# Scaled input ahead of three norms, a projection moved into the last retention head, and shorter spreads, in a two-block kernel

**Profile.** How to read it: one execution, slowest core, us unless ns; L and a number is a source line. 1 busy time by engine, 2 the same in 40 slices (tenths; PEclk the granted TensorE clock), 3 DMA queues, 4 the chain that set the end, 5 groups by cost and what they waited for, 6 DMA issues and landing times.

```text
span 1738.9 us, 21252 instructions
## 1 busy us (share of the span) xinstructions
PE 1659.4 (95%) x7260; PEld 1338.0 (77%) x7260; DVE 880.2 (51%) x1317; ACT 583.0 (34%) x779; POOL 740.4 (43%) x342
## 2 busy tenths in 40 slices
PE   6999899899899999999999999999999899999997
PEld 4785577777777888888878888788887688888886
DVE  7899887878667333333375271451734511111114
ACT  4424343244524322222243342333424432222233
POOL 4699132454244444444444233233322344444442
PEclk9999899999999999999999999999999899999998
DMA  7542265375365555555442222222211223222221
GB/s 296 182 172 82 73 215 190 122 248 200 109 231 201 195 197 184 194 200 181 169 169 78 86 83 93 69 77 80 84 59 61 73 96 102 92 96 98 96 76 58
DMA packets 65293, 233.37 MB, mean 134 GB/s; under 512 B 7248, under 2 KB 7248, under 8 KB 64976
## 3 DMA queue, kind: packets, MB, share of 16 engines
q1 hardware_dynamic: 65232, 232.56, 38.8%
HBM read 230.43 MB, written 2.10 MB: 134 GB/s over the span
## 4 chain that ended last, share of the span: by engine, by line
issue 62%; POOL 32%; DVE 3%; PE 2%; ACT 1%; POOLq 1%; DMA 0%; DVEq 0%; ACTq 0%
POOL w_lo L455 28%; POOL cv_acc L498 2%; PE bank L1396 1%; POOL cv_y L480 1%; PE bank L1397 1%; PE bank L1398 1%; POOL diag L492 1%; POOL sq L492 1%; DVE mods_ring L1011 1%; DVE cv_acc L1011 0%; POOLq L454 0%; POOLq L516 0%; DVE mod L1019 0%; DVE ssum L1048 0%; ACT x L865 0%
## 5 line engine op out<-in xcount | busy, mean ns | idle before, releaser
L455 POOL TENSOR_TENSOR w_lo<-w_raw,w_hi 128x1024 fp32r<-128x1024 f32 x272 | 663.8, 2445 | 955.8 <-ACT w_hi L531 933.9
L1396 PE MATMUL bank<-h_hi,w_hi 128*128 128x512 f32 x1344 | 532.6, 396 | 19.7 <-POOL w_lo L455 12.4
L1397 PE MATMUL bank<-h_lo,w_hi 128*128 128x512 f32 x1344 | 526.0, 391 | 0.0
L1398 PE MATMUL bank<-h_hi,w_lo 128*128 128x512 f32 x1344 | 525.6, 391 | 0.0
L531 ACT ACTIVATE w_hi<-w_raw 128x1024 fp32r<-128x1024 f32 x268 | 281.6, 1052 | 254.0 <-PE bank L1398 242.1
L1396 PEld LDWEIGHTS bank<-h_hi,w_hi 128*128 128x128 f32 x1344 | 254.2, 189 | 83.8 <-POOL w_lo L455 16.2
L1397 PEld LDWEIGHTS bank<-h_lo,w_hi 128*128 128x128 f32 x1344 | 253.9, 189 | 54.0 <-issue 1.9
L1398 PEld LDWEIGHTS bank<-h_hi,w_lo 128*128 128x128 f32 x1344 | 253.9, 189 | 53.9
L1396 PE MATMUL bank<-f_hi,w_hi 128*128 128x512 f32 x624 | 247.2, 396 | 12.5 <-POOL w_lo L455 5.7
L1397 PE MATMUL bank<-f_lo,w_hi 128*128 128x512 f32 x624 | 246.6, 395 | 0.0
L1398 PE MATMUL bank<-f_hi,w_lo 128*128 128x512 f32 x624 | 244.6, 392 | 0.0
(11 more groups left out here) (211 smaller groups left out, 1464.5 us busy)
## 6 DMA issues: line engine op xcount, KB each, us to landing
mods_ring<-w_mods_in SPq DMA_DIRECT2D x152, 512.0 KB, 5.8
w_raw<-ff_in_in SPq DMA_DIRECT2D x88, 512.0 KB, 3.3
w_raw<-ret_in SPq DMA_DIRECT2D x64, 512.0 KB, 3.3
w_raw<-ff_out_in SPq DMA_DIRECT2D x32, 512.0 KB, 3.3
w_raw<-cv_ab_in SPq DMA_DIRECT2D x16, 512.0 KB, 5.2
w_raw<-ff_tail_in SPq DMA_DIRECT2D x16, 384.0 KB, 3.1
w_raw<-cv_g_in SPq DMA_DIRECT2D x8, 512.0 KB, 3.4
w_raw<-cv_out_in SPq DMA_DIRECT2D x8, 512.0 KB, 3.8
```

What stands on the lines that cost most here:

```text
L455: pool.tensor_tensor(w_lo[:, s, :], w_raw[:, s, :], w_hi[:, s, :].bitcast(F32), ALU.subtract).then_inc(lo_done, 1)
L1396: pe.matmul(out, w_h, m_h, start=start, stop=False)
L1397: pe.matmul(out, w_h, m_l, start=False, stop=False)
L1398: return pe.matmul(out, w_l, m_h, start=False, stop=stop)
```

**Old kernel.**

| what | value |
|---|---|
| time, median of 3 runs | 1741.49 us (1740.19 to 1742.0) |
| the profiled execution, its own time | 1740.72 us |
| its span in the trace | 1738.9 us |
| PE busy | 1659.4 us (95%) |
| PE weight loads (PEld) busy | 1338.0 us (77%) |
| DVE busy | 880.2 us (51%) |
| ACT busy | 583.0 us (34%) |
| POOL busy | 740.4 us (43%) |
| granted PE clock, mean | 0.979 of full speed |

**Reference program.**

```python
def rmsnorm(x, g):
    y = x * rsqrt(mean(x * x, axis=-1) + EPS)
    return y * g
def modulate(h, shift, scale):
    return h * (1.0 + scale) + shift
def swiglu(h, w_in, w_out):
    gate, up = split(h @ w_in, 2)
    return (silu(gate) * up) @ w_out
def retention_mixer(h, w_in, w_out, ...):      # 4 heads
    q, k, v, g = split(h @ w_in)
    y = retention(rotary(q), rotary(k), v)     # both directions, one decay mask per head
    y = (y - mean(y)) * rsqrt(var(y) + EPS)    # per head and token
    return (silu(g) * y) @ w_out
def second_block(x, c, ...):
    for i in range(2):
        sh1, sc1, g1, sh2, sc2, g2 = split(silu(c) @ w_ada[i] + b_ada[i], 6)
        h = modulate(rmsnorm(x, norm_mix_g[i]), sh1, sc1)
        m = fourier_mixer(h) if i == 0 else retention_mixer(h)
        x = x + g1 * m
        h = modulate(rmsnorm(x, norm_ffn_g[i]), sh2, sc2)
        x = x + g2 * swiglu(h)
    return modulate(rmsnorm(x, final_norm_g), shf, scf)
```

**Change tried.**

- The norms n3, n4 and n5 are taken from x*aff as n2 is: while the output projection ahead of the norm ends, ACT and DVE write the high and low parts of x*aff into h_hi and h_lo, chunk by chunk. The first two of four tiles of the next projection are computed from them (`first_tiles`). They are scaled by the inverse afterwards, and get the share of the shift, which PE forms in 32 products of two columns for each norm, placed between the products of chunks 3 to 7. The other two tiles, and all later ones, use h as before, which is written over x*aff chunk by chunk. The `keep_busy` products of these three norms go.
- `spread` no longer builds diagonals: PE takes one column of the inverse with a step of zero as its weights, and the unit matrix as the moving operand.
- The third head's projection moves to the last head, behind its result, and the last head's gate stands ahead of its result; the last head's y goes into v_hi and v_lo.
- In the head norms all four squares are summed on DVE, and `stat` takes one sum over the partitions instead of two.
- The token table of the Fourier mixer goes into h_hi and h_lo instead of the four weight slots.

```diff
 
-SH = {n: i + 1 for i, n in enumerate((2,))}
-RB = {n: i + 2 for i, n in enumerate(n for n in SH if n != 2)}
+SH = {n: i + 1 for i, n in enumerate((2, 3, 4, 5))}
+RB = {n: i + 2 for i, n in enumerate((3, 4, 5))}
...
-AHEAD = ('n2',)
+AHEAD = ("n2", "n3", "n4", "n5")
+EARLY = (3, 4, 5)
 XA0 = {s: DC * i for i, s in enumerate(AHEAD)}
...
-    [(s + "m", 3), (s, 3)] if s[0] == "h" else [(s, DC if s in AHEAD else DC - 1)])])
+    [(s + "m", 3), (s, 4)] if s[0] == "h" else [(s, DC if s in AHEAD else DC - 1)])])
 SQ0, _ = starts([(s, 4 if s[0] == "h" else DC) for s in STATS])
 SPREAD = {s: i for i, s in enumerate(s for s in STATS if s != "n2")}
 
...
 
+        table = lambda b: b[:].rearrange("p (s c) n -> p s (c n)", s=SLOTS)[:, :, 0:2 * TW]
+        tab_hi, tab_lo = table(h_hi), table(h_lo)
+
...
@@ -513,6 +525,14 @@
                 tap(k)
 
             first = U0["cv_out"]
+            with pool.Fori(0, (U0["fr_2"] - first) // SLOTS) as i:
+                for s in range(SLOTS):
+                    lo_part(SLOTS * i + (first + s), s)
+            for s in range(SLOTS):
+                pool.wait_ge(hi_done, U0["fr_2"] + s + 1)
+                pool.tensor_tensor(tab_lo[:, s, :], w_raw[:, s, 0:2 * TW], tab_hi[:, s, :].bitcast(F32),
...
@@ -549,12 +569,25 @@
                 act.wait_ge(const_ready, 1)
                 act.activation(stdev[:], ps_stat[:, 0:4], ACT.Sqrt, bias=eps[:], scale=1.0 / n).then_inc(std_ready, 1)
 
-            def norm(n):
+            def norm(n, name=None, place=None):
+
 
                 for c in range(DC):
+                    if name and c < DC - 1:
+                        act.wait_ge(xa_used, (DC - 1) * (RB[n] - 2) + c + 1)
+                    elif name:
+                        wait_unit(act, name, 1)
                     act.wait_ge(m_ready, H0[n] + c + 1)
                     act.activation(h_hi[:, c, :], m_buf[:, c % 2, :], ACT.Identity,
                                    bias=mod[:, SHIFT[n] + c:SHIFT[n] + c + 1]).then_inc(hh_ready, 1)
+                    if name and c in (3, 4):
+                        wait_unit(act, name, c - 3)
+                        act.activation(place(c - 3), bank[c - 3][:], ACT.Copy).then_inc(left[c - 3], 1)
+                        if c == 3:
+                            refill(name, 0)
+                if name:
+                    act.activation(rb[:], ps_bc[:], ACT.Copy).then_inc(rb_ready, 1)
+                    refill(name, 1)
 
...
@@ -715,6 +749,11 @@
                 if j % 2:
                     refill("pl_grp", j // 2)
             out("pl_out", "n2", ahead=f_hi, shift=float(T))
+            for s in range(SLOTS):
+                u = U0["fr_2"] + s
+                act.wait_ge(raw_in[s], 16 * (u // SLOTS + 1))
+                wait_unit(act, "pl_out", DC - 1)
+                act.activation(tab_hi[:, s, :], w_raw[:, s, 0:2 * TW], ACT.Copy).then_inc(hi_done, 1)
...
                             refill(name, 2 * q + 1, i)
-                    out(f"out{layer}{p}", stat if p == len(PARTS) - 1 else None)
-
-            ffn(0, "n4")
+
+                for p, n in enumerate(PARTS):
+                    name = f"in{layer}{p}"
+                    if p == 0:
+                        act.wait_ge(sh_ready, COPIED[n_norm])
+                        act.wait_ge(first_scaled, 2 * (RB[n_norm] - 2) + 1)
+                        act.activation(s_buf[:, 0, :], s_buf[:, 0, :], ACT.Silu,
+                                       bias=sh_sum[:, 0:1]).then_inc(first_gate, 1)
+                        act.wait_ge(first_z, layer + 1)
+                        hi(f_hi[:, 0, :], 0)
+                        pairs(name, 0, (1,))
+                    with act.Fori(1 if p == 0 else 0, n // 2) as i:
+                        pairs(name, i, (0, 1))
+                    if p < len(PARTS) - 1:
+                        out(f"out{layer}{p}", None)
+                    else:
+                        out(f"out{layer}{p}", stat, ahead, first, shift)
+
+            ffn(0, "n4", 3, ahead=h_hi, first=2, shift=1.0)
             std(ST["n4"], D)
-            norm(4)
+            norm(4, "qk0", lambda q: yh[:, q, :])
 
 
...
-            head_squares(h)
-            gate_silu(f"g{h}", 1)
-            gate_silu(f"g{h}", 2)
+            for s in range(SLOTS):
+                gate_silu(f"g{h}", s)
+            copy_result(0, h)
+            head_squares(0, h)
+            refill(f"ro{h - 1}", 0)
+            refill(f"ro{h - 1}", 1)
             std(ST[f"h{h}"], DV)
-            gate_silu(f"g{h}", 3)
+            refill(f"ro{h - 1}", 2)
             for j in range(4):
                 act.wait_ge(z_ready, ZR0[f"y{h}"] + j + 1)
-                hi(f_hi[:, j, :], j % 2)
+                hi(v_hi[:, j, :], j % 2)
+            refill(f"ro{h - 1}", 3)
             name = f"ro{HEADS - 1}"
             load_table(ACT.Sqrt)
             for j in range(DC):
                 wait_left(act, name, j)
-                square("n5", j, x[:, j, :])
                 if j % 2:
                     refill(name, j // 2)
+                square("n5", j, x[:, j, :])
+                if j == 0:
+                    act.wait_ge(aff_ready, 5)
+                    shift_hi(5, 1.0)
+                scaled_hi(h_hi, 5, (j,))
             std(ST["n5"], D)
-            norm(5)
-            ffn(1, "n6")
+            norm(5, "in10", gate_and_up)
+            ffn(1, "n6", 5)
             std(ST["n6"], D)
             for c in range(DC):
...
 
                 v.wait_ge(std_ready, stat + 1)
                 v.reciprocal(rstd[:], stdev[:]).then_inc(rstd_ready, 1)
-                v.wait_ge(rstd_ready, stat + 1)
-
-            def spread(stat):
-
-                inverse(stat)
-                for j in range(4):
-                    v.tensor_scalar(diag[:, j * P:(j + 1) * P], ident[:], rstd[:, j:j + 1], None,
-                                    ALU.mult).then_inc(diag_ready, 1)
-
+                
             def norm(n, stat, lo=True):
 
                 if STATS[stat] not in AHEAD:
                     prepare(n)
-                spread(stat)
+                inverse(stat)
                 v.wait_ge(aff_ready, n)
                 v.wait_ge(bc_done, SPREAD[STATS[stat]] + 1)
                 for c in range(DC + 1):
@@ -949,6 +1004,22 @@
                                                h_hi[:, c - 1, :].bitcast(F32), ALU.add,
                                                ALU.subtract).then_inc(hl_ready, 1)
 
+            def shift_sums(n, name):
+
+
+                wait_unit(v, name, 1)
+                v.tensor_copy(sh_raw[:, 0:4], ps_stat[:, 4:8]).then_inc(sh_copied, 1)
+                v.wait_ge(sh_copied, COPIED[n])
+                v.tensor_tensor(sh_sum[:, 0:2], sh_raw[:, 0:4:2], sh_raw[:, 1:4:2], ALU.add).then_inc(sh_ready, 1)
+
+            def scale_first(n, name, place):
+
+
+                v.wait_ge(rb_ready, RB[n])
+                for q in range(2):
+                    wait_left(v, name, q)
+                    v.tensor_tensor(place(q), place(q), rb[:], ALU.mult).then_inc(first_scaled, 1)
+
             def sum_mods(g, i=0):
...
+            gate_and_up = lambda q: (s_buf, z_buf)[q][:, 0, :]
+            out("fr_out", 2, "n3", g=19, upto=4, ahead=(h_hi, h_lo), first=2, shift=1.0)
             g = 23
             norm(3, ST["n3"])
-
...
+
+                for p, chunks in enumerate(PARTS):
+                    name, z0 = f"in{layer}{p}", Z0[f"f{layer}{p}"]
+                    if p == 0:
+                        scale_first(n, name, gate_and_up)
+                        v.wait_ge(first_scaled, 2 * (RB[n] - 2) + 2)
+                        v.wait_ge(first_gate, layer + 1)
+                        v.scalar_tensor_tensor(z_buf[:, 0, :], z_buf[:, 0, :], sh_sum[:, 1:2], s_buf[:, 0, :],
+                                               ALU.add, ALU.mult).then_inc(first_z, 1)
+                        lo(f_lo[:, 0, :], f_hi[:, 0, :].bitcast(F32), z0, 0)
+                        pairs(name, z0, 0, (1,))
+                        if g is not None:
+                            sum_mods(g)
+                    with v.Fori(1 if p == 0 else 0, chunks // 2) as i:
+                        if g is not None:
+                            sum_mods(g, i)
+                        pairs(name, z0, i, (0, 1))
                     if g is not None:
                         g += chunks // 2
                     if p == 0:
                         add_bias(SHIFT[n] + 2 * DC, DC)
                         v.wait_ge(mod_step, steps["mod"])
...
             add_bias(SHIFT[4] + 2 * DC, DC)
 
...
 
+            def first_rotary():
+
+
+                z0 = Z0["qk0"]
+                with_shift = lambda j, turn: v.scalar_tensor_tensor(
+                    m_buf[:, j, :], yh[:, j, :], sh_sum[:, j:j + 1], rot[:, turn, :], ALU.add, ALU.mult)
+                v.wait_ge(first_scaled, 2 * (RB[4] - 2) + 2)
+                v.wait_ge(sh_ready, COPIED[4])
+                with_shift(0, 0).then_inc(rot_step, 1)
+                with_shift(1, 1).then_inc(rot_step, 1)
```

(237 more changed lines are left out.)

192 lines of the change are left out of this document (106 added, 86 removed).

**Predicted.** PE was taken to bound the kernel, by its waits and products nothing reads. Norms 18 us, last head 4, diagonals 2 and table 1 made 25 us: 1717 us, range 1706 to 1730.

**After the run.** Run time stayed within half a per cent, down by 0.4%.

The changed kernel takes 1734.9 us (median of 6 runs, 1732.6 to 1738.1) against 1741.7 us before: a ratio of 0.996, interval 0.9944 to 0.9977. It is faster, by 6.8 us where 25 were forecast. The profiled spans are 1738.9 us before and 1730.8 us after.

The account below looks back on a forecast made before the run.

Parts of the forecast that it names:

- the three norms: At n3, n4 and n5: tiles from x*aff fill gaps of 38.7 us, 21 us of cost and waiting stay, 18 us won.
- The gaps at n3 and n4: PE's gap at each of these norms: about 11.8 us, from n5's 15.1 us and 2.15 us of idle at n4.
- What stays per norm: At n3, n4 and n5: column sums and spread, about 1 us each, plus 32 shift products, 3.8 us; 5.8 us each.
- The last head: Of 5.4 us PE loses there, 4 us counted as won, since the wait for y's low part is 3.7 us.
- 3.5 us of waiting: At n5: left as PE's wait because DVE, already 5.44 us behind, gets one more operation per chunk.
- The shorter spread: At n0, n1 and n6: the diagonals, 1.19 us, leave the path; 2 us counted as won.
- the moved table: Token table out of the weight slots: saves perhaps 1 us of waits on w_lo.
- the way to the other side: Strongest case against a gain: shift products, norm chain and bank copies eat all gains; ends at about 1747 us.
- shift products at 0.23 us: In the adverse case, each shift product displaces a full product of 0.23 us at 96 places, 22 us.
- ScalarE's copies of the banks: In the adverse case, ACT's bank copies delay the weights; no separate size given.
- the later spread: In the adverse case, the norm chain behind it leaves PE waiting 4 us per norm.

**Why the prediction was wrong.**

The forecast was 1717 us, 25 us faster; measured was 6.8. The direction was right, and at n3 and n4 the idea too: the products that nothing reads and the waits there were filled with tiles from x*aff, the input scaled ahead of its norm.

The main cause of the small gain: the fill moved the critical path from TensorE to VectorE's queue with its partners ScalarE and GpSimd, and the three norms, forecast to give 18 us, gave nothing in sum. By stretch n3 won 2.8 and n4 3.4 us, then v of the first head, right behind n4, lost 5.1 and n5 lost 1.7. Against the forecast, n5 fell short by 7.5 us (5.8 forecast), n3 and n4 by 5.8 together (12 forecast), and the last head by 4.7 (4 forecast); the loss behind n4 had no term.

- **The gaps at n3 and n4 were sized from n5.** The sum took 11.8 us for each, most of it from n5's rows, where the granted clock was 0.52. In the trace of the kernel before they were 9.6 us (524.52 to 534.13) and 9.4 us (896.80 to 906.19), at a clock of 0.82 and 0.83: a set of column sums took about 1 us there, 1.86 at n5. This step cost the forecast 4.6 us.
- **What stays per norm was about right.** Forecast were 5.8 us. At n4 the four tiles take 28.1 us where 96 products at 0.2275 us need 21.8, so 6.3 us stay. A tile product with a shift product (two columns wide, for the shift's share) starts 0.34 us after the last one instead of 0.23, so the 32 cost 3.7 us; 3.8 was estimated.
- **Behind n4 the forecast had nothing.** The first two tiles are scaled, shifted and rotated by VectorE with both operands in SBUF, and GpSimd forms the low parts of three weight units in the same 9 us. These operations took 9.5 us where 2.9 are enough (3.51, 2.35 and 3.62 us against 1.30, 0.15 and 1.41), and TensorE waited 3.2 us for the k rotary; then its clock dropped to 0.61. With these low parts cut to 8 of 1024 columns, v of the first head fell from 26.9 to 21.8 us.
- **The last head won nothing, 4 us were forecast.** The forecast took the wait for y, 3.7 us, as won, since other work stands in front of it, and did not price what VectorE has to do meanwhile: eight updates of x that had been made earlier (those of the third head's projection, which now stands here), and four gate products that fell on three low parts of GpSimd, 8.13 us instead of 2.49. TensorE waited 5.5 us for the reciprocal behind them. With GpSimd's low parts cut to 8 columns, the stretch fell from 87.9 to 80.9 us; with the reciprocal moved ahead of the gate products alone, to 83.6 us. So the hold-up by GpSimd and the order of VectorE's queue both had a share.
- **At n5 3.5 us of waiting were counted, and 1.3 and 7.4 came.** This step missed by the most; the 3.5 us were a guess from the 5.4 us of waiting there before. VectorE needed 7.5 us for two chunks of the last projection and TensorE 5.6, so the sum of squares came late. ScalarE's order was the larger part: the change put the rounding of the next weights ahead of every second square, which came 0.95 us later for it. With the square put first again, VectorE needed 5.9 us, the wait fell to 3.3 us, and the n5 stretch from 104.3 to 97.7 us. GpSimd's hold-up of the odd chunk's low part (1.8 instead of 0.75 us) was the other: with GpSimd's low parts cut, VectorE needed 6.4 us and the wait was 5.7; with both, 5.6 and 2.2. As the change stands, it costs time at n5: with this norm as before, the stretch takes 98.8 us. That edit also puts the square first, so the order is what cost the time; with the right order the tiles from x*aff are 1.1 us ahead of the norm as before, in one execution of each, and not the 5.8 forecast.
- **The shorter spread and the moved table are not settled.** 3 us were counted for them: the inverse is now put on all partitions without scaled diagonals, and the Fourier mixer's token table left the weight slots. The stretches where they lie won 2.3, 2.1 and 0.9 us in the profiled execution, but with the same code they differed by 5.9, 1.8 and 2.1 us between executions. The table was counted as 1 us of waits on low parts of weights. In the Fourier mixer's projection these rose instead, from 1.8 to 4.2 us, while a wait of 2.8 us ahead of it went.

Of the way to the other side that the prediction named, shift products at 0.23 us did not happen (0.12 us each), nor did ScalarE's copies of the banks delay the weights: from n3 on, waits on low parts were 2.9 us against 1.7. TensorE did wait behind the later spread, 3.2 us behind n4, but not at n3. The 1747 us given for that way was not added up from its prices. One gain was not forecast: with one sum over the partitions instead of two (about 0.9 us for each head), and a rotary wait of 1.3 us less, the heads 0 to 2 took 4.3 us less.

Left open: why the half clock behind a wait lasts as long as it does. At n5 the granted clock was at its lower level, half speed, for 12 us (0.51) behind a wait of 2.2 us (short low parts and the square first), and 0.71 over 5.8 us behind one of 3.3 us (the square first alone), so a shorter wait did not always mean a shorter stretch, and filling the wait with products that nothing reads won 0.9 us of it. Part of this may be the execution and not the kernel: at n6, behind all edits, the same spread took 1.05 us in some executions and 1.9 in others. The Trainium skill, "TensorE: Matmul & The Clock Gate", section "HAM oscillation — how this bites in real kernels", tells of matrix products that follow a wait at the low rate. The traces agree, with a granted clock of 0.51 over the 5 us behind the changed kernel's wait at n5 and 0.53 over the 15 us behind the one with short low parts.

**What to carry to other kernels.**

Before a wait of TensorE is filled, put the queues of the engines that feed it in order over the same stretch: each must be done with its own work in the time of the filler, and what TensorE waits for must not stand behind work that it does not need (a weight rounding ahead of a square, gate products ahead of a reciprocal). Where GpSimd runs long operations on SBUF, and VectorE's operations beside them grow as they did here, keep one operand of VectorE's critical operations in PSUM, or move the two apart in time. Size each gap from its own rows, since the clock differs from place to place.

**What the runs showed of the hardware.**

A VectorE operation with two SBUF operands was held up by GpSimd's low parts of 2.4 us: 0.69 us became up to 2.9, and a sum of 8 columns took 2.35 us instead of 0.15. Sums with one operand in PSUM stayed at 0.70 us, also the 13 of 24 that ran beside a GpSimd operation. With GpSimd's operations cut to 8 columns, four gate products took 2.49 us instead of 8.13. The half clock behind a wait of TensorE was in no proportion to the wait: 12 us at 0.51 behind 2.2 us, 5.8 us at 0.71 behind 3.3 us, and 5 us at 0.51 behind 7.4 us, in one execution each. A 2-column product with its own weights added 0.12 us between 512-column ones.
